# A decoder layer's first weight loads: asked for one tile of x sooner, in another order, with two blocks held outside the ring

## The chip, the cores and the metric

The kernel runs on the 8 cores of one Trainium2 chip, one sequence of the batch per core, with no exchange between cores. The metric is the device time of the slowest core in microseconds.

## The reference

One decoder layer: layer norm of x, a token mixer with two branches (gated linear attention and multi-head latent attention), then a squared-ReLU MLP, each with a residual and a layer norm. The change touches the start of the latent attention:

```
h = layer_norm(x, ln_in_g, ln_in_b)                       # x: 2048 x 1024 per core
q_lat  = h @ w_in[:, 3088:3472]                           # 384 columns
kv_lat = h @ w_in[:, 3472:3792]                           # 256 latent + 64 rope-key columns
a_lr   = h @ w_in[:, 3072:3088]                           # low-rank input of the decay
q  = rms_norm(q_lat) @ w_q_b                              # 8 heads x (128 + 64 rope)
c_kv = rms_norm(kv_lat[:, :256]); k_rope = rope(kv_lat[:, 256:])
kv = c_kv @ w_kv_b                                        # 8 heads x (128 key + 128 value)
# causal softmax attention, GLA branch, gates, output projection, MLP follow
```

## The kernel before

The sequence is worked through in four groups of 512 tokens; every group passes through the whole layer before the next. All weights of a group come as 38 blocks, named in BLOCKS in the order of use, from one DRAM stream into a ring of four SBUF slots of 1 MB (bf16). GpSimd issues these loads, each as soon as the block four places earlier has been used up. For group 0 the block BA is loaded in two parts: the keys-values latents' columns once three tiles of x have landed, and the rope key's columns (each twice, plain and swapped) once the fourth has. BQ holds the queries' latent columns and 128 columns of the decay's low-rank input. TensorE works in program order: transposes of x, keys-values latents, queries' latents, rope key, decay input, then the expansions KVK, KVV, WQB0 and WQB1. V keeps the attention's values of all four groups, four rows of 1024 per group.

Of the kernel before, what the change touches and what calls it, by code (L numbers as in the profile page):

```python
# [37 lines left out]
class Banks:  # L38
# [47 lines left out]
NG = 4  # L86
SEQ = 2048
D = 1024
NSLOT = 4
WELEMS = 4096  # L90
NPV = 80
C_AT = 256
# [12 lines left out]
BLOCKS = [  # L105
# [12 lines left out]
NB = len(BLOCKS)  # L118
BLK_ID = {b[0]: i for i, b in enumerate(BLOCKS)}
BLK_OFF = []  # L120
_o = 0
for _n, _kc, _nn in BLOCKS:
    BLK_OFF.append(_o)
    _o += _kc * _nn
WTOT = _o

def key_order(g):


    whole = [[(kt, 0, 0)] for kt in range(4 * g)]  # L130
    m = [[(4 * g, 0, 0)], [(4 * g + 1, P, 0), (4 * g + 3, 3 * P, 3 * P)], [(4 * g + 2, 2 * P, 2 * P)]]
    if g == 0:
        return m
    return whole[:-2] + [m[0], whole[-2], m[1], whole[-1], m[2]]
# [16 lines left out]
def parts(g, w):  # L151

    return [slice(0, 256), slice(256, 512)] if w == 1 or g == NG - 1 else [slice(0, TG)]
# [5 lines left out]
def block_end(name, g):  # L159

    if name[:3] in ('WOM', 'BGM', 'WOG', 'BGG'):
        return ({'WOM': 'my', 'BGM': 'mg', 'WOG': 'gy', 'BGG': 'gg'}[name[:3]], g, int(name[3]) * 4 + 3)
    if name[:3] == 'BKQ':
        return ('gq', g, int(name[3]) * 2 + 1)
    if name[:3] == 'WQB':
        return ('qs', g, int(name[3]) * 2 + 1)
    if name[:3] == 'BGV':
        return ('gv', g, int(name[3]), 3)
    if name[:2] == 'BR':
        return ('r', g, int(name[2]) * 4 + 3)  # L170
    if name[:4] == 'WOUT':
        return ('wo', g, int(name[4]) * 4 + 3, 1)
    if name[:3] == 'FF1':
        return ('f1', g, int(name[4]) // 4, int(name[4]) % 4, 3)
    if name[:3] == 'FF2':
        hf = int(name[4]) // 4
        return ('f2', g, hf, (int(name[4]) % 4) * 2 + 1, len(parts(g, 2)) - 1 if hf else 0)
    return {'BA': ('krs', g), 'BQ': ('alr', g), 'KVK': ('kt', g, 7), 'KVV': ('v', g, 3, 1)}[name]
# [106 lines left out]
def build_program():  # L285
# [3 lines left out]
    pos_d = nc.dram_tensor("pos", [1, SEQ], I32, kind="ExternalInput").ap()  # L289
    ws_d = nc.dram_tensor("wstream", [P, WTOT], F32, kind="ExternalInput").ap()  # L290
    pv_d = nc.dram_tensor("pvec", [P, NPV], F32, kind="ExternalInput").ap()
# [6 lines left out]
    with ExitStack() as st:  # L298
        def sb(name, shape, dt):
            return st.enter_context(nc.sbuf_tensor(name, shape, dt))  # L300

        def sem(name):
            return st.enter_context(nc.semaphore(name))
# [3 lines left out]
        V = sb("V", [P, 16, 1024], BF16)  # L307
        Sst = sb("Sst", [P, 4, 256], F32)
        Sbf = sb("Sbf", [P, 4, 256], BF16)
        WS = [sb(f"ws{i}", [P, WELEMS], BF16) for i in range(NSLOT)]  # L310
# [23 lines left out]
        T = Banks(nc, st)  # L334
        plan_psum(T)

        w_in = [sem(f"weights_in{i}") for i in range(NSLOT)]
        latent_in = sem("latent_weights_in")
        const_in, pv_in, wa_in = sem("constants_in"), sem("parameters_in"), sem("decay_weights_in")
        x_in = [sem(f"x_in{i}") for i in range(4)]  # L340
        pos_in = sem("positions_in")
# [43 lines left out]

        def weights(name, g):

            i = g * NB + BLK_ID[name]
            _, kc, n = BLOCKS[BLK_ID[name]]
            return WS[i % NSLOT][:, 0:kc * n].rearrange("p (k n) -> p k n", k=kc), w_in[i % NSLOT], 16 * (i // NSLOT + 1)  # L390

        def h_count(g, w, c, a=0):
            return g * 24 + w * 8 + a * 8 + c + 1
# [50 lines left out]
        def pe_program(e):  # L444
            pe = Lane(e)

            def claim(*key):

                for tile_done in T.vacant(*key):
                    pe.wait_ge(*tile_done)  # L450

            def proj(key, wv, col0, rhs, m=P, chunk_ready=None, cols=slice(0, TG)):

                claim(*key)
                n = len(rhs)
                for kc in range(n):
                    if chunk_ready:
                        pe.wait_ge(*chunk_ready(kc))
                    ins = e.matmul(T[key][0:m, 0:cols.stop - cols.start], wv[:, kc, col0:col0 + m], rhs[kc][:, cols], start=(kc == 0), stop=(kc == n - 1))  # L459
                ins.then_inc(T.fills(*key), 1)  # L460

            def first_latents(wv):

                for i in range(2):
                    claim('c', 0, i)
                for kc in range(8):
                    pe.wait_ge(h_ready, h_count(0, 0, kc))
                    for i in range(2):
                        ins = e.matmul(T[('c', 0, i)], wv[:, kc, C_AT + i * 128:C_AT + 128 + i * 128], Rb[:, kc, :], start=(kc == 0), stop=(kc == 7))
                        if kc == 7:  # L470
                            ins.then_inc(T.fills('c', 0, i), 1)
# [42 lines left out]
            def gate_tile(kind, g, c):  # L514
                wG, sG, nG = weights(f"{'BGM' if kind == 'mg' else 'BGG'}{c // 4}", g)
                pe.wait_ge(sG, nG)
                proj((kind, g, c), wG, c % 4 * 128, rb)
# [40 lines left out]
            for g in range(NG):  # L558

                wv, s, n = weights('BA', g)  # L560
                if g == 0:
                    pe.wait_ge(latent_in, 16)
                    first_latents(wv)
                    pe.wait_ge(setup, 1)
                else:
                    pe.wait_ge(s, n)
                    pe.wait_ge(h_ready, h_count(g, 0, 7))
                    for i in range(2):
                        proj(('c', g, i), wv, C_AT + i * 128, rb)
                if g > 0:  # L570
                    ln_stats(g - 1, 2, 0, [6, 7])
                wq, s, n = weights('BQ', g)
                pe.wait_ge(s, n)
                for i in range(3):
                    proj(('q', g, i), wq, i * 128, rb)
                stat(('cstat', g), lat_sq, 5 * g, [5, 6])
# [2 lines left out]
                proj(('kr', g), wv, 0, rb)  # L579
                stat(('qstat', g), lat_sq, 5 * g + 2, [7, 8, 9])  # L580
                proj(('krs', g), wv, 128, rb)
                proj(('alr', g), wq, 384, rb)
                wv, s, n = weights('KVK', g)
                pe.wait_ge(s, n)
# [4 lines left out]
                wv, s, n = weights('KVV', g)  # L589
# [11 lines left out]
                for hb in range(2):  # L601
                    wv, s, n = weights(f'WQB{hb}', g)
# [117 lines left out]
                for pair in range(2):  # L720
                    heads = (2 * pair, 2 * pair + 1)
                    wKQ, s, n = weights(f'BKQ{pair}', g)
# [8 lines left out]
                    wV, s, n = weights(f'BGV{pair}', g)  # L731
# [65 lines left out]
                for a, cols in enumerate(parts(g, 1)):  # L797
                    for c in range(8):
                        if a == 0 and c % 4 == 0:
                            wv, s, n = weights(f'WOUT{c // 4}', g)  # L800
# [6 lines left out]
                for hf in range(2):  # L807
                    wvs = []
                    for q in range(4):
                        wv, s, n = weights(f'FF1_{hf * 4 + q}', g)  # L810
# [9 lines left out]
                    for a, cols in enumerate(parts(g, 2) if hf and g == NG - 1 else []):  # L820

                        for c in range(8):
                            wv, s, n = weights(f'FF2_{4 + c // 2}', g)
# [3 lines left out]
                    for q in range(0 if hf and g == NG - 1 else 4):  # L827
                        wv, s, n = weights(f'FF2_{hf * 4 + q}', g)
# [698 lines left out]

        def pool_program(e):
            pool = Lane(e)
            total = NG * NB  # L1530
            for g in range(NG):
                for i in range(g * NB + (NSLOT if g else 0), min((g + 1) * NB + NSLOT, total)):
                    name, kc, n = BLOCKS[i % NB]
                    off = BLK_OFF[i % NB]
                    if i == 0:

                        for tt in range(3):
                            pool.wait_ge(x_in[tt], 16)
                        e.dma_start(out=weights(name, 0)[0][:, :, C_AT:], in_=ws_d[:, off:off + kc * n].rearrange("p (k n) -> p k n", k=kc)[:, :, C_AT:]).then_inc(latent_in, 16)
                        pool.wait_ge(x_in[3], 16)  # L1540
                        e.dma_start(out=weights(name, 0)[0][:, :, 0:C_AT], in_=ws_d[:, off:off + kc * n].rearrange("p (k n) -> p k n", k=kc)[:, :, 0:C_AT]).then_inc(w_in[0], 16)
                        continue
                    if i >= NSLOT:
                        pool.wait_ge(*T.full(*block_end(BLOCKS[(i - NSLOT) % NB][0], (i - NSLOT) // NB)))
                    e.dma_start(out=WS[i % NSLOT][:, 0:kc * n], in_=ws_d[:, off:off + kc * n]).then_inc(w_in[i % NSLOT], 16)  # L1545

        def sp_program(e):
            sp = Lane(e)
# [82 lines left out]
def prepare_shared(inp):  # L1631
# [37 lines left out]
    for i in range(8):  # L1669
        mats[f'FF1_{i}'] = w_ff1[:, i * 512:(i + 1) * 512]  # L1670
        hf, q = i // 4, i % 4
        mats[f'FF2_{i}'] = w_ff2[hf * 2048:(hf + 1) * 2048, q * 256:(q + 1) * 256]
    ws = np.empty((P, WTOT), np.float32)
    for (name, kc, n), off in zip(BLOCKS, BLK_OFF):
# [45 lines left out]
```

## Time and profile before

| | us |
|---|---|
| time, median of 3 runs | 1417.53 (1416.73 to 1437.42) |
| time of the profiled execution | 1413.18 |
| its span on the slowest core | 1411.2 (cores: 1403.5 to 1411.2) |
| TensorE busy with matmuls | 1311.0 (93%) |
| VectorE busy | 745.2 (53%) |
| ScalarE busy | 784.2 (56%) |
| GpSimd busy | 83.4 (6%) |
| share of TensorE in the chain that ended last | 74% |

The span runs from the first to the last instruction of the slowest core. Busy time is a share of that span. The chain that ended last is followed back from the last instruction, at each step to what released it.

### The profile page before, as it was taken

The numbers are of one execution on the slowest core, as the hardware profiler recorded it, in microseconds if no ns is written. First come the engines' busy times: TensorE is split into PE (matmuls) and PEld (weight loads), VectorE is DVE, ScalarE is ACT, GpSimd is POOL, SyncE is SP. The second block draws the span as 40 slices with busy tenths as digits, with TensorE's granted clock in tenths as the row PEclk, the third lists the DMA queues.
The fourth block names the chain that finished last, engine by engine and source line by source line (L and its number), as shares of the span: only waits on it lengthen the run. The fifth ranks groups of instructions, "written<-read, shape, count | busy, mean of one in ns | idle before, by whom it ended". The sixth has DMA issues, their size and how long they took to land.

```text
span 1411.2 us, 24459 instructions; the slowest of 8 cores (1403.5 to 1411.2 us)
## 1 busy us (share of the span) xinstructions
PE 1311.0 (93%) x7919; PEld 659.8 (47%) x8016; DVE 745.2 (53%) x1362; ACT 784.2 (56%) x1333; POOL 83.4 (6%) x157
## 2 busy tenths in 40 slices
PE   3869999999989999999989999999999999999996
PEld 2334547444444446544434344654443434556455
DVE  6644556544674456626455345663645334656235
ACT  2447677324387675514358667551446767667135
POOL 1000000000000000000000000000000000000000
PEclk9989999999999999999999999999999999999998
DMA  8736979999783967999682396799978117676981
GB/s 159 111 58 96 150 117 168 197 185 184 137 172 78 158 124 121 205 186 183 133 164 83 56 158 120 141 203 183 181 134 150 56 46 129 129 134 118 163 150 60
DMA packets 44537, 193.45 MB, mean 137 GB/s; under 512 B 4992, under 2 KB 9344, under 8 KB 27136
## 3 DMA queue, kind: packets, MB, share of 16 engines
q0 software_dynamic: 23824, 153.10, 64.6%
q1 hardware_dynamic: 20160, 38.35, 8.9%
q8 instruction: 70, 1.15, 0.3%
q10 hardware_dynamic: 432, 0.43, 0.1%
q14 instruction: 51, 0.42, 0.1%
HBM read 329.49 MB, written 15.47 MB: 244 GB/s over the span
## 4 chain that ended last, share of the span: by engine, by line
PE 74%; ACT 8%; DVE 7%; issue 7%; DMA 3%; another core or an unknown queue 1%; DVEq 0%; ACTq 0%; POOL 0%; SPq 0%; POOLq 0%
PE psb L459 53%; PE psb L737 4%; ACT AR L1072 3%; PE psb L482 3%; PE psb L652 3%; PE psb L632 2%; DMA ws<-wstream 2%; PE psb L683 1%; DVE AR L1505 1%; PE psb L630 1%; PE psb L544 1%; PE psb L540 1%; DVE xin L1200 1%; PE psb L596 1%; DMA AR<-x 1%
## 5 line engine op out<-in xcount | busy, mean ns | idle before, releaser
L459 PE MATMUL psb<-Rb,ws 128*128 128x512 bf16 x2036 | 468.7, 381 | 13.6 <-DMA ws<-wstream 6.0
L459 PE MATMUL psb<-AR,ws 128*128 128x512 bf16 (+1 forms) x2403 | 467.8, 346 | 13.6 <-DVE AR L1498 4.2
L459 PEld LDWEIGHTS psb<-AR,ws 128*128 128x128 bf16 x2432 | 236.0, 98 | 226.8 <-issue 27.5
L459 PEld LDWEIGHTS psb<-Rb,ws 128*128 128x128 bf16 x2096 | 203.0, 98 | 257.0 <-issue 28.3
L1112 ACT ACTIVATE TMP<-psb 128x512 f32<-128x512 f32 x128 | 73.8, 602 | 201.9 <-PE psb L459 189.6
L1072 ACT ACTIVATE AR<-psb 128x1024 bf16<-128x1024 f32 (+1 forms) x144 | 139.0, 976 | 51.2 <-PE psb L630 49.4
L1545 POOL DMA_DIRECT2D ws<-wstream x151 | 80.9, 536 | 1271.5 <-PE psb L459 1146.2
L1505 DVE TENSOR_TENSOR AR<-TMP 128x512 bf16<-128x512 f32 x128 | 85.3, 687 | 68.7 <-ACT TMP L1112 68.6
L652 PE MATMUL psb<-AR,V 64*128 64x512 bf16 (+3 forms) x640 | 96.1, 353 | 25.4 <-DVE AR L1449 14.9
L996 ACT ACTIVATE AR<-R 128x256 bf16<-128x256 f32 (+1 forms) x104 | 48.0, 461 | 116.5 <-DVE R L1330 67.4
L632 PE MATMUL psb<-AR,KT 64*128 64x512 bf16 (+3 forms) x640 | 85.1, 349 | 7.1 <-DVE TMP L1438 4.4
L652 PEld LDWEIGHTS psb<-AR,V 64*128 64x128 bf16 x640 | 36.4, 95 | 78.9 <-issue 59.4
L1522 DVE SCALAR_TENSOR_TENSOR R<-R,psb 128x512 f32<-128x512 f32 x32 | 22.0, 688 | 80.2 <-PE psb L459 80.2
L843 ACT ACTIVATE AR<-psb 128x512 bf16<-128x512 f32 x48 | 28.7, 598 | 61.1 <-PE psb L737 39.0
L1449 DVE TENSOR_TENSOR AR<-AR,MU 128x256 bf16<-128x256 bf16 x64 | 16.9, 289 | 82.1 <-ACT AR L1072 82.0
L1330 DVE TENSOR_TENSOR R<-R,psb 128x512 f32<-128x512 f32 (+1 forms) x40 | 23.0, 580 | 70.2 <-PE psb L459 70.2
L737 PE MATMUL psb<-ws,Rb 128*128 128x512 bf16 x248 | 58.1, 379 | 0.4
L630 PE MATMUL psb<-AR,KR 64*128 64x512 bf16 (+3 forms) x320 | 54.8, 347 | 0.0
L482 PE MATMUL psb<-Rb,ws 128*128 128x256 bf16 x384 | 44.2, 272 | 3.0 <-ACT Rb L1009 2.9
L997 ACT ACTIVATE AR<-R 128x256 bf16<-128x256 f32 (+1 forms) x104 | 46.7, 449 | 0.0
L632 PEld LDWEIGHTS psb<-AR,KT 64*128 64x128 bf16 x640 | 29.2, 95 | 37.1 <-issue 23.2
L482 PEld LDWEIGHTS psb<-Rb,ws 128*128 128x128 bf16 x384 | 35.3, 97 | 11.0 <-issue 4.7
(162 smaller groups left out, 1474.5 us busy)
## 6 DMA issues: line engine op xcount, KB each, us to landing
ws<-wstream POOLq DMA_DIRECT2D x135, 1024.0 KB, 12.7
ws<-wstream POOLq DMA_DIRECT2D x8, 768.0 KB, 10.4
AR<-x_features SPq DMA_DIRECT2D x12, 512.0 KB, 47.4
h_spill<-AR SPq DMA_DIRECT2D x24, 256.0 KB, 22.6
out<-TMP SPq DMA_DIRECT2D x24, 256.0 KB, 3.5
R<-h_spill SPq DMA_DIRECT2D x24, 256.0 KB, 4.2
ws<-wstream POOLq DMA_DIRECT2D x10, 512.0 KB, 10.2
xin<-x SPq DMA_DIRECT2D x6, 512.0 KB, 13.6
```

Source lines behind the costliest of these rows:

```text
L459: ins = e.matmul(T[key][0:m, 0:cols.stop - cols.start], wv[:, kc, col0:col0 + m], rhs[kc][:, cols], start=(kc == 0), stop=(kc == n - 1))
L482: ins = e.matmul(T[key][:, cols], wvs[t // 4][:, kc, t % 4 * 128:t % 4 * 128 + 128], Rb[:, kc, cols], start=(kc == 0), stop=(kc == 7))
L630: ins = e.matmul(st_[:, hl, at:at + TG - q0], KR[rows, keys], AR[rows, QR[p], q0:TG], start=False, stop=(kt == order[i][-1][0]))
L632: e.matmul(st_[:, hl, at:at + TG - q0], KT[rows, 2 * p + piece, keys], AR[rows, 5 + 2 * p + piece, q0:TG], start=(piece == 0 and kt == ord ...
L652: ins = e.matmul(T[('o', g, p, hl)][:, q0:TG], V[rows, kt, h * P:(h + 1) * P], AR[rows, PT[(p * ntile + i) % 8] + hl, at:at + TG - q0], st ...
L737: ins = e.matmul(T[key], Rb[:, kc, tt * P:(tt + 1) * P], wV[:, kc, :], start=(kc == 0), stop=(kc == 7))
L996: e.activation(AR[:, s1, cols], R32[:, c, cols], AF.Copy).then_inc(ln_in, 1)
L997: e.activation(AR[:, s2, cols], R32[:, c, cols], AF.Square).then_inc(ln_in, 1)
L1072: e.activation(AR[:, pt:pt + 2, c0:TG], T[('s', g, p, i)][:, :, c0:TG], AF.Exp, scale=ATT_SCALE).then_inc(T.empties('s', g, p, i), 1)
L1112: e.activation(TMP[:, j % 4, :], T[('f1', g, hf, j // 4, j % 4)], AF.Relu).then_inc(T.empties('f1', g, hf, j // 4, j % 4), 1)
L1505: e.tensor_tensor(AR[:, j, :], TMP[:, j % 4, :], TMP[:, j % 4, :], ALU.mult).then_inc(ff_h, 1)
L1545: e.dma_start(out=WS[i % NSLOT][:, 0:kc * n], in_=ws_d[:, off:off + kc * n]).then_inc(w_in[i % NSLOT], 16)
```

## The change

The three first requests of weights become four: they go out when two tiles of x have landed, and the order is the keys-values latents' columns of BA, the 384 query columns of BQ, the rope key's columns of BA, the decay columns of BQ. Each has a semaphore, and TensorE waits for each where it first uses it. For group 0 alone, WQB0 and WQB1 go to rows 4 to 9 of V, which are not written before group 1, and are asked for without waiting for a ring slot. They take no place in the ring in group 0, so all later blocks move two places forward in it.

```diff
+EARLY = ('WQB0', 'WQB1')
+
+def ring_place(i):
+    return i if i < BLK_ID['WQB0'] else i - len(EARLY)
+
+def ring_block(j):
+    return j if j < BLK_ID['WQB0'] else j + len(EARLY)
...
-        latent_in = sem("latent_weights_in")
+        latent_in = [sem("kv_latent_weights_in"), sem("q_latent_weights_in")]
+        early_in = [sem(f"early_weights_in{i}") for i in range(len(EARLY))]
...
         def weights(name, g):
-            i = g * NB + BLK_ID[name]
             _, kc, n = BLOCKS[BLK_ID[name]]
+            if g == 0 and name in EARLY:
+                e_ = EARLY.index(name)
+                return V[:, 4 + 3 * e_:7 + 3 * e_, :], early_in[e_], 16
+            i = ring_place(g * NB + BLK_ID[name])
             return WS[i % NSLOT][:, 0:kc * n].rearrange("p (k n) -> p k n", k=kc), w_in[i % NSLOT], 16 * (i // NSLOT + 1)
...
-                    pe.wait_ge(latent_in, 16)
+                    pe.wait_ge(latent_in[0], 16)
                     first_latents(wv)
...
                 wq, s, n = weights('BQ', g)
-                pe.wait_ge(s, n)
+                pe.wait_ge(*((s, n) if g else (latent_in[1], 16)))
                 for i in range(3):
                     proj(('q', g, i), wq, i * 128, rb)
...
                 proj(('krs', g), wv, 128, rb)
+                pe.wait_ge(s, n)
                 proj(('alr', g), wq, 384, rb)
...
         def pool_program(e):
-            for g in range(NG):
-                for i in range(g * NB + (NSLOT if g else 0), min((g + 1) * NB + NSLOT, total)):
-                    ...
-                    if i == 0:
-                        for tt in range(3):
-                            pool.wait_ge(x_in[tt], 16)
-                        e.dma_start(out=weights(name, 0)[0][:, :, C_AT:], ...).then_inc(latent_in, 16)
-                        pool.wait_ge(x_in[3], 16)
-                        e.dma_start(out=weights(name, 0)[0][:, :, 0:C_AT], ...).then_inc(w_in[0], 16)
-                        continue
-                    if i >= NSLOT:
-                        pool.wait_ge(*T.full(*block_end(BLOCKS[(i - NSLOT) % NB][0], (i - NSLOT) // NB)))
-                    e.dma_start(out=WS[i % NSLOT][:, 0:kc * n], in_=ws_d[:, off:off + kc * n]).then_inc(w_in[i % NSLOT], 16)
+            def first_parts(name, cols, sem_):
+                ...
+                e.dma_start(out=weights(name, 0)[0][:, :, cols], in_=...[:, :, cols]).then_inc(sem_, 16)
+
+            for tt in range(2):
+                pool.wait_ge(x_in[tt], 16)
+            first_parts('BA', slice(C_AT, 512), latent_in[0])
+            first_parts('BQ', slice(0, 384), latent_in[1])
+            first_parts('BA', slice(0, C_AT), w_in[0])
+            first_parts('BQ', slice(384, 512), w_in[1])
+            for i in range(2, NG * NB):
+                ...
+                if i < NB and name in EARLY:
+                    e.dma_start(out=weights(name, 0)[0], in_=...).then_inc(early_in[EARLY.index(name)], 16)
+                    continue
+                j = ring_place(i)
+                if j >= NSLOT:
+                    before = ring_block(j - NSLOT)
+                    pool.wait_ge(*T.full(*block_end(BLOCKS[before % NB][0], before // NB)))
+                e.dma_start(out=WS[j % NSLOT][:, 0:kc * n], in_=ws_d[:, off:off + kc * n]).then_inc(w_in[j % NSLOT], 16)
```

## Rows read from the trace of the kernel before

**Rows 1.** Timeline, 9 to 52 us: start, duration, engine, line, operation, idle before and releaser.
```profile
13.15 1.03 POOL L1539 DMA_DIRECT2D ws<-wstream  x1 [12.45 <-DMA AR<-x]
...
24.41 0.21 PEld L469 LDWEIGHTS psb<-Rb,ws 128*128 128x128 bf16 x2 [0.22 <-issue]
...
31.15 0.58 PE L459 MATMUL psb<-Rb,ws 128*128 128x512 bf16 x1 [6.04 <-DMA ws<-wstream]
```

**Rows 2.** Windows of the start: busy time by engine, granted clock, DMA share, GB/s.
```profile
24.80:31.10 6.30, 0.31 (x2) 0.00 (x0) 5.37 (x11) 1.09 (x2) 0.00 (x0) 0.91 1.00 161
31.10:36.90 5.80, 5.53 (x13) 2.05 (x15) 0.00 (x0) 0.60 (x1) 0.00 (x0) 0.51 0.85 138
36.90:45.50 8.60, 8.38 (x38) 3.65 (x38) 3.23 (x5) 5.50 (x9) 0.53 (x1) 1.00 0.00 1
```

**Rows 3.** Waits of TensorE over the whole run: total us, times, longest.
```profile
PE psb L459 <- DMA ws<-wstream: 6.8, 3, 6.0
```

More of the change, by code:

```diff
@@ L1529, in pool_program @@
             pool = Lane(e)
-            total = NG * NB
-            for g in range(NG):
-                for i in range(g * NB + (NSLOT if g else 0), min((g + 1) * NB + NSLOT, total)):
-                    name, kc, n = BLOCKS[i % NB]
-                    off = BLK_OFF[i % NB]
-                    if i == 0:
-                        for tt in range(3):
-                            pool.wait_ge(x_in[tt], 16)
-                        e.dma_start(out=weights(name, 0)[0][:, :, C_AT:], in_=ws_d[:, off:off + kc * n].rearrange("p (k n) -> p k n", k=kc)[:, :, C_AT:]).then_inc(latent_in, 16)
-                        pool.wait_ge(x_in[3], 16)
-                        e.dma_start(out=weights(name, 0)[0][:, :, 0:C_AT], in_=ws_d[:, off:off + kc * n].rearrange("p (k n) -> p k n", k=kc)[:, :, 0:C_AT]).then_inc(w_in[0], 16)
-                        continue
-                    if i >= NSLOT:
-                        pool.wait_ge(*T.full(*block_end(BLOCKS[(i - NSLOT) % NB][0], (i - NSLOT) // NB)))
-                    e.dma_start(out=WS[i % NSLOT][:, 0:kc * n], in_=ws_d[:, off:off + kc * n]).then_inc(w_in[i % NSLOT], 16)
+            def first_parts(name, cols, sem_):
+                _, kc, n = BLOCKS[BLK_ID[name]]
+                off = BLK_OFF[BLK_ID[name]]
+                e.dma_start(out=weights(name, 0)[0][:, :, cols], in_=ws_d[:, off:off + kc * n].rearrange("p (k n) -> p k n", k=kc)[:, :, cols]).then_inc(sem_, 16)
@@ new lines, in pool_program @@
+            for tt in range(2):
[5 more added lines that the diff above has]
+            for i in range(2, NG * NB):
+                name, kc, n = BLOCKS[i % NB]
+                off = BLK_OFF[i % NB]
+                if i < NB and name in EARLY:
+                    e.dma_start(out=weights(name, 0)[0], in_=ws_d[:, off:off + kc * n].rearrange("p (k n) -> p k n", k=kc)).then_inc(early_in[EARLY.index(name)], 16)
+                    continue
[4 more added lines that the diff above has]
+                e.dma_start(out=WS[j % NSLOT][:, 0:kc * n], in_=ws_d[:, off:off + kc * n]).then_inc(w_in[j % NSLOT], 16)
```

## The prediction

> The change acts in the first 45 us, ahead of group 0's key and value expansions. There TensorE, which carries the chain of waits, finishes the keys-values latents at 24.7 us and then idles 6.0 us, until the queries' block has landed behind 1.0 MB of the first block, 256 columns of which nobody needs yet [rows 1]. This is nearly all of the 6.8 us that TensorE waits for weights in the whole run [rows 3]. The idle time has an aftermath: the granted clock is 1.00 before it and 0.51 in the 5.8 us behind it, where the engine got through only 13 matmuls [rows 2], spaced by 0.43 us against 0.24 later.
>
> The change takes 0.5 MB of rope-key columns and 0.25 MB of decay columns out from ahead of the queries' weights. At the 161 GB/s of that stretch [rows 2] this is 4.8 us, and the first request leaves when the second tile has landed, about 2 us sooner than 13.15 us [rows 1]. Together about 6.5 us, so the 0.75 MB lands near 24.5 us and the wait closes to between 0 and 1 us: 5.5 us gained. With no pause the clock should stay up, and 13 matmuls at 0.24 instead of 0.43 us give 2.5 us more. What is needed next comes in time: keys' and values' blocks land in the same total as before, by about 35 us, with DMA idle from 36.9 to 45.5 us [rows 2]. The query expansions in V and the shifted ring ask sooner for blocks that TensorE hardly waits for (0.8 us in all), so I count nothing. VectorE's angle work ends near 31 us and just clears the way. No later work is tied to a fixed time, so the 8 us carry to the end: 1417.5 - 8 = 1409.5 us.
>
> The strongest way to the other side: the strided column parts, in short rows and beside x tiles 3 and 4, move so slowly that the transposes run 2 us late, the queries' part still lands near 31 us, and the clock falls as before: 1420 us.
>
> I predict 1409.5 us, with 1405.5 to 1415 us 8 times in 10; faster by over 2% 0.01, within 2% 0.98, slower by over 2% 0.01.

## The result

| | before | after |
|---|---|---|
| time, median of 22 runs each on the same chips | 1416.57 us | 1408.73 us |
| ratio of the times | | 0.9952, 95% interval 0.9941 to 0.9963 |
| time of the profiled execution | 1413.18 us | 1407.64 us |
| its span on the slowest core | 1411.2 us | 1405.9 us |
| spans of the eight cores | 1403.5 to 1411.2 us | 1393.5 to 1405.9 us |

The change makes the kernel faster by 0.48%: 0.0048 x 1416.57 = 6.8 us, by the interval 5.2 to 8.4 us. The ratio is worked out from the undisturbed runs of both.

### The profile page after: what moved, and what is told of

Read it like the earlier page. It is cut to its first block, busy times and chain, and to the rows that moved or that the text cites. A ratio compares the mean times of both kernels' runs of the same rounds, so it can differ in the third digit from the quotient of the medians.

```text
span 1405.9 us, 24457 instructions; the slowest of 8 cores (1393.5 to 1405.9 us)
## 1 busy us (share of the span) xinstructions
PE 1310.7 (93%) x7919; PEld 660.9 (47%) x8016; DVE 745.1 (53%) x1362; ACT 784.1 (56%) x1333; POOL 84.2 (6%) x158
## 4 chain that ended last, share of the span: by engine, by line
PE 73%; ACT 8%; DVE 8%; issue 7%; DMA 2%; another core or an unknown queue 1%; DVEq 0%; ACTq 0%; SPq 0%; POOLq 0%
PE psb L476 52%; PE psb L755 4%; ACT AR L1090 3%; PE psb L499 3%; PE psb L670 3%; PE psb L650 2%; DVE AR L1523 1%; PE psb L701 1%; PE psb L648 1%; PE psb L561 1%; PE psb L557 1%; DVE xin L1218 1%; DMA AR<-x 1%; PE psb L614 1%
## 5 line engine op out<-in xcount | busy, mean ns | idle before, releaser
L476 PE MATMUL psb<-Rb,ws 128*128 128x512 bf16 x2036 | 466.0, 379 | 7.4 <-ACT TMP L1130 2.0
L476 PE MATMUL psb<-AR,ws 128*128 128x512 bf16 (+1 forms) x2356 | 456.1, 344 | 16.6 <-DVE AR L1523 5.8
L476 PEld LDWEIGHTS psb<-AR,ws 128*128 128x128 bf16 x2384 | 231.0, 98 | 223.3 <-issue 27.3
L476 PEld LDWEIGHTS psb<-Rb,ws 128*128 128x128 bf16 x2096 | 202.6, 98 | 248.3 <-issue 17.4
```

## The profile after

Helper lines moved: the projections' matmuls are L476 (L459 before), the first latents L486 (L469), the four first requests L1552 (L1539 and L1541). The page of the kernel after, its busy times and clock:

```profile
span 1405.9 us, 24457 instructions; the slowest of 8 cores (1393.5 to 1405.9 us)
## 1 busy us (share of the span) xinstructions
PE 1310.7 (93%) x7919; PEld 660.9 (47%) x8016; DVE 745.1 (53%) x1362; ACT 784.1 (56%) x1333; POOL 84.2 (6%) x158
```

TensorE is busy for 1310.7 us against 1311.0 and the span is 5.3 us shorter, so between these two slowest cores nearly all that went is idle time. The low clock behind the wait would show as busy time; in this sum it is nearly made up for by core 4's first latents, which ran at a low clock after the change (5.30 us against 3.61 us on core 6 before). The timeline of the kernel after, 9 to 45 us of its slowest core, core 4, beside [rows 1]:

```profile
10.28 4.12 POOL L1552 DMA_DIRECT2D ws<-wstream  x4 [9.59 <-DMA AR<-x]
...
21.99 5.30 PE L486 MATMUL psb<-Rb,ws 128*128 128x512 bf16 x16 [2.00 <-DVE R L1194]
...
27.12 5.34 PE L476 MATMUL psb<-Rb,ws 128*128 128x512 bf16 x23
...
32.30 0.59 PE L511 MATMUL psb<-AR,ONES 128*128 128x512 bf16 x2
```

The same stretch of the kernel before, behind the 6.04 us of [rows 1]:

```profile
31.96 7.33 PE L459 MATMUL psb<-Rb,ws 128*128 128x512 bf16 x22 [0.22 <-issue]
39.12 0.59 PE L494 MATMUL psb<-AR,ONES 128*128 128x512 bf16 x2
```

The request stands 2.9 us earlier (10.28 against 13.15 us; 9.5 against 12.7 us in the mean of the eight cores), and the queries' latents follow the keys-values latents with no idle time in brackets, where [rows 1] has 6.04 us. The statistic behind them (L511) starts at 32.30 us, against 39.12 us (L494) before. Windows of the same core, beside [rows 2]: stretch, length, busy time of the five engines, granted clock, DMA share, GB/s.

```profile
22.00:27.10 5.10, 5.10 (x16) 1.99 (x17) 4.89 (x9) 2.78 (x5) 0.00 (x0) 0.67 1.30 167
27.10:32.30 5.20, 5.15 (x24) 2.35 (x24) 3.77 (x7) 2.28 (x4) 0.00 (x0) 1.00 1.18 143
32.30:38.70 6.40, 6.17 (x29) 2.67 (x29) 3.25 (x5) 4.92 (x8) 0.53 (x1) 1.00 1.04 147
```

The 24 matmuls of the queries' latents have a granted clock of 1.00, where the stretch behind the wait had 0.51. DMA no longer falls idle ahead of the expansions: its share is 1.04 where the last of [rows 2] has 0.00. Waits of TensorE over the run after (total us, times, longest), beside [rows 3]:

```profile
PE psb L476 <- DMA ws<-wstream: 1.0, 1, 1.0
```

The 6.8 us of waits for weights on the slowest core fell to 1.0, and that one lies behind the first 100 us; in the mean of the eight cores they fell from 5.2 to 0.5 us. What sets the pace now is shown by the chain of the kernel after, its first 33 us in order of time (start, duration, what):

```profile
1.96 10.57 DMA AR<-x
12.62 0.70 DVE LST L1159
...
17.32 1.92 PE psb L520 x9
19.32 0.79 ACT Rb L888
...
21.99 5.30 PE psb L486 x16
27.29 0.21 PE psb L476
27.50 0.05 issue
27.56 4.91 PE psb L476 x22
32.47 0.43 PE psb L511 x2
```

The chain of the kernel before had this piece, the load of the queries' weights:

```profile
15.67 15.24 DMA ws<-wstream
```

No load of weights is in the first 33 us of the chain any more: x lands, is normalised and transposed, and TensorE runs from the first latents on without a stop.

One core is a poor witness here, because the cores differ: before, the wait for the queries' weights was 3.2 us on core 4 and 6.0 us on cores 2 and 6. So the next table has means over all eight cores, from the timeline and the waits of each, with the experiments that follow. "Statistic" is the start of the ones-matmuls behind the queries' latents, "24 matmuls" the time from the first matmul of these latents to it, "scores" the first rope piece of the attention scores, "group 1" the first moments of group 1's tokens.

| us, mean of 8 cores | first latents start | wait for the queries' weights | 24 matmuls | statistic | scores | group 1 | span |
|---|---|---|---|---|---|---|---|
| before | 21.7 | 4.85 | 7.14 | 38.2 | 65.6 | 295.5 | 1407.0 |
| after | 21.3 | 0.05 | 5.18 | 30.4 | 57.0 | 287.0 | 1399.5 |
| order alone | 21.8 | 0.79 | 5.18 | 31.9 | 58.7 | 288.0 | 1400.0 |
| sooner request alone | 21.8 | 2.20 | 5.53 | 33.9 | 60.9 | 290.3 | 1402.4 |
| V rows undone | 21.6 | 0.00 | 5.18 | 30.8 | 57.9 | 287.5 | 1399.1 |
| wait filled | 21.6 | 1.45, behind the added matmuls | 5.18 | 36.1 | 62.7 | 292.1 | 1403.2 |

Between before and after, 38.2 - 30.4 = 7.8 us are gained by the statistic, 8.6 by the first scores and 8.5 by group 1. All that was gained was gained in the first 60 us. Each row is one execution. The 7.8 us are 4.8 of wait and 2.0 of faster matmuls behind it; most of the rest is 0.4 us by which the first latents start sooner and 0.4 by which they are shorter, since they ran at a low clock (5.3 us instead of 3.6) on four cores before and on two after. In the kernels of the experiments it was three or four cores, so this part is not shown to be the change's doing.

## The experiments

The main theory: the wait for the queries' weights and the low clock behind it are the gain, and the order of the parts brings most of it. Rivals: the sooner request alone does it; the deeper ring (V rows) does it; the low clock has nothing to do with the wait.

### The order alone

The changed kernel with the request put back to the third tile of x and the query expansions in the ring. One thing besides the order still differs from the kernel before: no part waits for the fourth tile of x. That is small, as the first two requests were 1.46 us apart in the mean before and are 1.03 us apart without that wait.

```diff
-EARLY = ('WQB0', 'WQB1')
+EARLY = ()
...
-            for tt in range(2):
+            for tt in range(3):
                 pool.wait_ge(x_in[tt], 16)
```

> The new order of the four first parts alone: requests go out at the third tile of x as in the kernel before, the first query expansions stay in the ring. Main theory (the 0.75 MB taken out from ahead of the queries' weights pays): these weights land some 2.5 us later than in the changed kernel, so TensorE waits 1 to 2.5 us for them instead of 5.2 us (mean of the cores before), and most of the low clock behind the wait goes. Mean start of the keys-values statistic near 33 us against 38.2 before and 30.4 after the change; ratio to before about 0.9965. Rival (the sooner request is what pays): the wait stays near 4 us and the ratio near 0.9985.

Measured: ratio 0.9957 (0.9940 to 0.9973), or 6.1 us; the statistic at 31.9 us. Four cores waited 1.4 to 1.7 us, four not at all. The timeline of core 6, one that waited:

```profile
22.97 3.61 PE L486 MATMUL psb<-Rb,ws 128*128 128x512 bf16 x16 [1.49 <-ACT Rb L888]
28.27 5.34 PE L476 MATMUL psb<-Rb,ws 128*128 128x512 bf16 x24 [1.68 <-DMA ws<-wstream]
33.44 0.59 PE L511 MATMUL psb<-AR,ONES 128*128 128x512 bf16 x2
```

A wait of 1.68 us is left, and the 24 matmuls behind it take 5.2 us: the clock stays up. The order alone brings 6.3 of the 7.8 us at the statistic, a little more than expected. From the first request to the first matmul of the queries' latents there were 18.4 us before (mean of eight cores) and 14.3 us here (mean of the four that waited), so the order makes these weights land 4.1 us sooner. The Trainium skill, "DMA: Bandwidth & Descriptors", section "Two DMAs through the same engine are not ordered", says that within one queue of one DMA engine descriptors start in order. These runs agree: the same bytes on the same queue let TensorE start 4.3 us sooner in the mean (26.7 against 31.0 us) once 0.75 MB stood behind and not ahead.

### The sooner request alone

The kernel before, with its request at the second tile.

```diff
-                        for tt in range(3):
+                        for tt in range(2):
                             pool.wait_ge(x_in[tt], 16)
...
-                        pool.wait_ge(x_in[3], 16)
```

> The requests alone sooner: the kernel before, its first block asked for when two tiles of x have landed and its second part right behind, order and ring as before. Main theory: the queries' weights still queue behind 1.0 MB of BA, land about 2.5 us sooner, the wait falls from about 5 to about 2.5 us, and the low clock behind it stays; statistic near 35.5 us, ratio about 0.998. Rival (the sooner request pays): wait gone, ratio 0.9955 to 0.996. Second rival (weights in flight beside the last tiles of x hold them up): transposes end later, ratio 1.000 or above.

Measured: ratio 0.9976 (0.9961 to 0.9990), or 3.4 us; the statistic at 33.9 us, 1.6 us sooner than expected. The requests left 3.1 us sooner in the mean (9.5 against 12.7 us) and the queries' latents started 2.6 us sooner. The wait fell to 2.20 us as expected, but on seven of eight cores the low clock went with it, which was not. These are the two kinds of core. Core 6, timeline:

```profile
21.15 3.61 PE L469 MATMUL psb<-Rb,ws 128*128 128x512 bf16 x16 [1.27 <-DVE R L1176]
28.38 8.15 PE L459 MATMUL psb<-Rb,ws 128*128 128x512 bf16 x24 [3.62 <-DMA ws<-wstream]
36.37 0.59 PE L494 MATMUL psb<-AR,ONES 128*128 128x512 bf16 x2
```

Core 3, timeline:

```profile
23.74 3.61 PE L469 MATMUL psb<-Rb,ws 128*128 128x512 bf16 x16 [1.56 <-DVE R L1176]
28.79 5.34 PE L459 MATMUL psb<-Rb,ws 128*128 128x512 bf16 x24 [1.44 <-DMA ws<-wstream]
33.96 0.59 PE L494 MATMUL psb<-AR,ONES 128*128 128x512 bf16 x2
```

With 3.6 us of wait the 24 matmuls take 8.0 us, with 1.4 us 5.2 us. The other six cores waited 1.1 to 2.7 us and all took 5.2 us. The windows of core 6, the wait and the matmuls behind it, have the granted clock third from the right:

```profile
24.80:28.40 3.60, 0.02 (x1) 0.05 (x2) 3.07 (x7) 0.93 (x2) 0.00 (x0) 0.84 0.99 160
28.40:36.30 7.90, 7.90 (x24) 2.98 (x25) 1.95 (x4) 1.19 (x2) 0.00 (x0) 0.64 0.58 98
```

The two halves are told apart by the traces and less by the times: the intervals of the two ratios, 0.9940 to 0.9973 and 0.9961 to 0.9990, overlap.

The second rival falls too: the first latents start at 21.8 us as before, so the requests beside the last tiles of x hold nothing up.

### The V rows undone

The changed kernel with the first query expansions back in the ring.

```diff
-EARLY = ('WQB0', 'WQB1')
+EARLY = ()
```

> The changed kernel with the first query expansions' weights back in the ring, so that no block moves forward in it. Main theory: the V rows are worth nothing, since TensorE waited for no later block; ratio to before 0.995 to 0.996, and the rope of milestones (statistic, values, first scores, second group) as in the changed kernel. Rival (a part of the gain comes from the deeper ring, which keeps DMA from falling idle from 37 to 45 us): TensorE waits for WQB0, BGM0 or WOM0 again and the ratio is 0.997 or more.

Measured: ratio 0.9945 (0.9927 to 0.9962), or 7.8 us, and the milestones within 0.9 us of the changed kernel's, group 1 and the span within 0.5. Waits of TensorE for weights on its slowest core, whole run:

```profile
PE psb L476 <- DMA ws<-wstream: 0.7, 1, 0.7
```

With the ring as before TensorE waits no longer for weights than in the changed kernel (1.0 us on its slowest core; 0.5 us in the mean of eight cores of either). On this core DMA has a share of 0.49 between 37 and 46 us (0.98 on the changed kernel's core 4), and that idle time costs nothing. The third part of the change is worth nothing that can be measured.

### The wait filled

The kernel before, with 16 matmuls put ahead of the wait. All loads and waits stay as they were; the added results are thrown away by the next projection's fresh start.

```diff
                 wq, s, n = weights('BQ', g)
+                if g == 0:
+                    claim('q', 0, 0)
+                    for i in range(16):
+                        e.matmul(T[('q', 0, 0)], wv[:, i % 8, C_AT:C_AT + 128], Rb[:, i % 8, :], start=True, stop=True)
                 pe.wait_ge(s, n)
```

> The kernel before, with 16 more matmuls of 128x512 (about 3.5 us at full clock) between the last latent of keys and values and the wait for the queries' weights; they use landed operands and write a bank that the next projection starts afresh. All loads and waits on them stay. Theory of the clock (the idle wait brings on the low clock behind it): the wait still ends where it did, near 30.5 to 31 us, but the 24 matmuls of the queries' latents take about 5.3 to 6 us instead of 6.7 to 8.1, the statistic starts 1.5 to 2 us sooner, ratio 0.9985 to 0.999. Rival (the low clock comes at that time whatever TensorE did before, or from the loads): the 24 matmuls take as long as before, ratio 1.000.

Measured: ratio 0.9993 (0.9962 to 1.0025), a gain of 1.0 us with an interval from 3.5 us lost to 5.4 us gained, so the times cannot tell the theories apart. The trace can. The timeline of core 6, its slowest (L576 are the added matmuls):

```profile
23.09 3.61 PE L469 MATMUL psb<-Rb,ws 128*128 128x512 bf16 x16 [1.70 <-ACT Rb L874]
26.54 3.62 PE L576 MATMUL psb<-Rb,ws 128*128 128x512 bf16 x16
32.88 5.34 PE L459 MATMUL psb<-Rb,ws 128*128 128x512 bf16 x24 [2.72 <-DMA ws<-wstream]
38.06 0.59 PE L494 MATMUL psb<-AR,ONES 128*128 128x512 bf16 x2
```

Windows of the same core, wait and the matmuls behind it:

```profile
27.00:32.80 5.80, 3.16 (x15) 1.25 (x13) 4.33 (x9) 0.67 (x2) 0.00 (x0) 1.00 0.98 149
32.80:38.00 5.20, 5.12 (x24) 2.38 (x25) 0.00 (x0) 1.19 (x2) 0.00 (x0) 1.00 0.89 174
```

The weights land when they did (the queries' latents start at 31.0 us in the mean, as before), and yet the 24 matmuls take 5.18 us on all eight cores, against 6.5 to 8.0 us before, and the granted clock is 1.00. So the low clock is an aftermath of the idle wait, and costs 2.0 us in the mean by the statistic; by the first scores 2.9 us are gained. These are figures of one profiled execution of each kernel. Idle time of up to 3.0 us that was left behind the added matmuls did no harm.

## Why the prediction was right

**What was forecast.** A gain of 8 us, 1409.5 us within 1405.5 to 1415; measured were 1408.73 us and a ratio of 0.9952 (0.9941 to 0.9963), a gain of 6.8 us (5.2 to 8.4). The main cause is the one forecast: TensorE stood idle for the queries' weights, 4.85 us in the mean of the cores, because 0.5 MB of rope-key columns was loaded ahead of them and 0.25 MB of decay columns together with them. With the new order and the sooner request the wait is 0.05 us, and the clock no longer falls behind it. Milestones below are means over the cores, from one profiled execution of each kernel: the 24 matmuls are those of the queries' latents, right behind the wait; the statistic is the ones-matmul behind them, at 38.2 us before and 30.4 us after; the first attention scores come at 65.6 and 57.0 us.

**The wait, forecast at 5.5 us.** It came to 4.8 us. The term was read from one core whose wait of 6.0 us was the longest of the eight; they ranged from 3.2 to 6.0.

**The clock, forecast at 2.5 us.** The mechanism was right: with the wait merely filled with matmuls, and the weights landing as late as before, the 24 matmuls behind it took 5.18 us instead of 7.14. This is 2.0 us in the mean. On the core that was read it was 2.8 us, more than the forecast, which took 0.24 us for a matmul at full clock where the traces have 0.216. The Trainium skill, "TensorE: Matmul & The Clock Gate", section "HAM oscillation — how this bites in real kernels", describes just this, a burst of matmuls starting slow again because it waited on DMA. The same page, section "Wait — 56ns, not 53.3ns?", states that matmuls of 512 columns follow each other at 426.7 ns at 1.2 GHz and at 215.7 ns at 2.4 GHz. The traces agree: weight loads behind the wait came every 0.43 us before, and 24 matmuls in 5.18 us are 216 ns each after.

**What the forecast left out, and luck.** The two terms at their measured mean are 4.8 + 2.0 = 6.8 us, yet the statistic came 7.8 us sooner and the first scores 8.6. Of the difference 0.8 us arose ahead of the wait, in first latents that started sooner and ran at the low clock on two cores instead of four; nothing shows that the change did this. Another 0.8 us arose behind the statistic: the way from there to the first scores was 28.3 us on four of the eight cores before, with a second stretch of low clock (granted 0.92 at 45 to 67 us), and 26.6 us on the other four and on all eight after. With the query expansions' weights put back into the ring two cores still took 28.3 us, with only the order changed one did, so what decides it stays open. That the forecast of 8 us lies so near these milestones is partly luck.

**The landing, 4.8 us sooner by the order and 2 us by the request.** Measured from the first request to the first matmul of the queries' latents, the new order alone took off 4.1 us (18.4 us before, 14.3 us on the four cores that still waited); the request alone, one tile of x sooner, left 3.1 us and let these matmuls start 2.6 us sooner. The sum, 6.7 us, is what was forecast (about 6.5), and the wait closed. As gain the two parts overlap. The order alone gained 6.3 us at the statistic (ratio 0.9957), the sooner request alone 4.3 us (ratio 0.9976), both together 7.4 us (ratio 0.9945). First, there were only 4.85 us of wait to win: the queries' latents start at the later of two moments, the end of the keys-values latents and the landing. Second, either half shortens the wait enough to keep the clock up on nearly all cores, so the clock's share is paid only once.

**The V rows and the deeper ring, forecast at nothing.** Right: with the first query expansions' weights put back into the ring of four slots, instead of rows of V, and the rest of the change kept, the ratio was 0.9945 (0.9927 to 0.9962), and the waits for weights did not grow.

**All 8 us carry to the end.** Within what the times can tell: the 6.8 us measured have an interval of 5.2 to 8.4. In the mean of the profiled cores 8.5 us are still there at the start of group 1 and 7.5 us at the end. The slowest cores' spans differ by less, 5.3 us, because the slowest core lay 4.2 us above the mean of its eight before and 6.4 us above it after. That this is the change's doing is not shown. Over the executions that the ratios rest on and whose cores are listed, the slowest core lay above the mean by 5.2 us with the kernel before (12 executions), by 6.7 us after (20, measured apart from the others), and by 4.6 us with the change less the V rows (3). Nor does the wait hold the cores together: with the wait merely filled with matmuls the queries' weights landed as late as before, and the statistic still spread from 33.5 to 38.1 us over the cores, as much as after the change (27.9 to 32.3 us); the 36.9 to 39.1 us before were one execution.

**The way to the slower side.** It was that short rows beside x tiles 3 and 4 delay the transposes and bring the queries' weights no sooner. Neither happened: the first latents start at 21.3 us in the mean against 21.7, and seven of eight cores no longer wait for the queries' weights at all, the eighth 0.4 us.

## What to carry to other kernels

Read what stands ahead of a waited-for load in its queue, and count the bytes that its first user does not need: here splitting two 1 MB blocks by the order of use, with no byte saved, gained 6.1 us and the sooner request alone 3.4, where both together gained 7.8, all against the same runs of the kernel before. Price a TensorE wait with its aftermath, the matmuls behind it at half clock (granted 0.51 here, 2.0 us in the mean behind 4.85 us of wait), and remember that shortening the wait can win back all of the aftermath before the wait is gone: with 2.2 us of wait left, seven of eight cores kept the clock. Read such a wait on all cores, since its length on the slowest one is not the mean. And compare milestones of several executions before calling a difference of a microsecond an effect.

## What the runs showed of the hardware

The clock stayed up though part of the wait was left. Behind 3.2 to 6.0 us of wait (eight cores before, one with the sooner request alone) the 24 matmuls took 6.5 to 8.0 us; behind 0 to 3.0 us, on every core of the other runs, they took 5.18 us to within 0.01. The clock was also low in the first latents on two to four cores of every kernel: on core 4 after, the window from 22.0 to 27.1 us has a granted clock of 0.67 and the 16 matmuls took 5.30 us, against 3.61 us on other cores. What TensorE did before was fp32 transposes and a pause of 2.0 us for ScalarE's and VectorE's first chunks. On other cores a pause of the same length there had no such effect, and no run tells what makes the difference; it costs a core 1.7 us.
